# Expert rows one by one, in two half-row gathers and two rings

## The chip, the cores and the metric

The kernel runs on one core of a Trainium2 chip. The metric is the device time of one execution in microseconds (us); several executions are timed and their median is given. One execution is also recorded by the hardware profiler, and every row shown here is from that one. Engines: PE is TensorE's matmul, PEld its weight load, DVE is VectorE, ACT is ScalarE, POOL is GpSimd, SP is SyncE. "PEclk" is the share of TensorE's full clock that was granted.

## The reference

Two transformer blocks run one after the other on 512 tokens of width 1024, in float32. The part that matters here is the last layer of the second block, a retrieval of single-neuron experts. For each token, 8 heads choose 16 of 16,384 experts each, so 128 experts a token, with a softmax gate for each:

```
u   = expert_down[experts]            # (128 tokens, 8, 16, 1024)
vv  = expert_up[experts]
act = gelu(einsum("thkd,td->thk", u, hb))          # exact GELU
out = einsum("thk,thkd->td", gates * act, vv)
```

It is done for four blocks of 128 tokens. Each chosen expert costs one dot of a down row with the token, and adds one scaled up row. The rows that a token needs are known only when its ranking of keys is done.

## The kernel before

Five engine programs are written out by hand, with semaphores between them. The last stretch of the kernel handles the experts in four **chunks** of 128 tokens (c = 0 to 3). Tokens lie on the 128 partitions, so one **row** (n = 0 to 511, 128 for each chunk) means one expert for each of the 128 tokens: one indirect DMA (a gather) that reads 128 rows of the table `experts`, in which a down row and an up row of 1024 numbers each stand side by side, 8 KB for a partition.

What happens to a row n:

- `pool_gather` (GpSimd) waits until the row that last used the place has been added, and starts the gather into the place `SLOTS[slot_no[n]]` (line 216 of the rows below is its helper). Rows 0 to 255 use `NRING` = 7 places; from row 256 on, memory of the finished attention work adds five more, 12 in all.
- `dve_dots` (VectorE) waits for the landing and multiplies the first half with the tokens and sums (`ttr`, line 187; in the trace CUSTOM_DVE_ANT_0 and DVE_READ_ACCUMULATOR2_ANT).
- `act_gelu` (ScalarE, line 164) and `dve_gate` (VectorE, line 170) turn the dot into the row's weight.
- `act_diag` (ScalarE) makes a 128x128 diagonal matrix of the weight, and `pe_add` (TensorE, line 153) multiplies it with the second half of the row and accumulates in PSUM. For some rows (`own_add`: every fourth of chunks 0 and 1 from row 24 on, every sixteenth of chunks 2 and 3) VectorE adds instead (`dve_add`, line 182).

Rows go in **groups** of `GG` = 2. In each turn of its loop an engine handles group g in its first step and group g-1 in the later ones: VectorE runs `dve_dots` of g, then `dve_gate` and `dve_add` of g-1; ScalarE runs `act_gelu` of g, then `act_diag` of g-1; TensorE runs `pe_add` of g-1. After each turn `steps_of` takes some steps of other work, in every engine's program order:

- in chunk 0 and the beginning of chunk 1, the attention, delta rule and query work of the second half of the tokens (`pe_main` and the like), and the ranking of keys for the next chunk (`dve_topk`);
- later, the ranking for the next chunk alone. Chunk 3 has none.

After the last row of a chunk, `pe_finish`, `dve_finish` and `store` finish its output, while the next chunk's first groups run. The row indices of chunk c are ready when `idx_ok` says so, and `pool_gather` waits for that too.

Of the kernel before, what the change touches and what calls it, by code (L numbers as in the profile page):

```python
# [19 lines left out]
BASE = LOW + 8192 + 6144  # L20
GG = 2

# [204 lines left out]
def build(nc, t, out):  # L227
    ctx = ExitStack()
    with ctx:
# [925 lines left out]
        sm = [room(4) for _ in range(4)]  # L1155
        NRING = (WORDS - LOW - t_at[0]) // 2048
        ring_mem = [room(2048) for _ in range(NRING)]
        T = tiles(over[:, 4096:6144], 8)
# [867 lines left out]
        def dve_topk(e, c):  # L2026
# [49 lines left out]
            if c > 1:  # L2076
                e.wait_ge(*g_in.at((c - 2, 127)))
            e.copy(eidx[c % 2], ea).then_inc(*idx_ok.tick(c))
# [70 lines left out]

        GROUPS = 128 // GG  # L2150
        more = [over[:, 2048:4096], over[:, 4096:6144], over[:, 6144:8192], kv_mem[:, 0:2048], kv_mem[:, 2048:4096]]
        SLOTS = ring_mem + more
        slot_no = [n % NRING if n < 256 else (n - 256 + 256 % NRING) % len(SLOTS) for n in range(512)]
        last_use, prev = {}, []
        for n in range(512):
            prev.append(last_use.get(slot_no[n]))
            last_use[slot_no[n]] = n
        g_in = landed("expert_landed", len(SLOTS))
        g_own = signal("expert_added_own")

        def own_add(n):

            s = n % 128
            return s >= 24 and (s % 4 == 1 if n < 256 else s % 16 == 9)
# [6 lines left out]
        def pool_gather(e):  # L2171
            for n in range(512):
                c, i = n // 128, n % 128
                e.wait_ge(*idx_ok.at(c))
                if prev[n] is not None:
                    e.wait_ge(*added(prev[n]))
                e.gather(SLOTS[slot_no[n]], t["experts"], eidx[c % 2][:, i:i + 1]).then_inc(
                    *g_in.tick((c, i), slot_no[n]))

        def dve_dots(e, c, grp):  # L2180
            n = 128 * c + GG * grp
            d = dots[(n // GG) % 8]
# [33 lines left out]
        def pe_add(e, c, grp):  # L2216
            for i in range(GG):
                s_i = GG * grp + i
                n = 128 * c + s_i
                if own_add(n):  # L2220
                    continue
                if s_i == 0:
                    for u in range(2):
                        ps.claim(("acc", c, u), (u,))
                        e.wait_ge(*ps.vacant(("acc", c, u)))
                e.wait_ge(*g_in.at((c, s_i)))
                e.wait_ge(*g_diag.at(n))
                for u in range(2):
                    ins = e.mm(ps["acc", c, u], diag[turn[n] % 8], SLOTS[slot_no[n]][:, 1024 + 512 * u:1536 + 512 * u],
                               s_i == 0, s_i == 127)  # L2230
                ins.then_inc(*g_mm.tick(n))
# [75 lines left out]
        def pe_experts(e):  # L2307
            main = pe_main(e, 1)
            before_rows(main, iter(()))
            for g, (c, grp) in enumerate(ALL_GROUPS):  # L2310
                if grp == 0:
                    ranks = iter(()) if c == 3 else wait_steps(32)
                    late = pe_tok(e, 3) if c == 2 else iter(())
                steps_of(c, grp, main, ranks)
                next(late, None)
                if g:
                    pe_add(e, *ALL_GROUPS[g - 1])
                if g and grp == 0:
                    pe_finish(e, c - 1)
# [3 lines left out]
        def act_experts(e):  # L2323
# [3 lines left out]
            for g, (c, grp) in enumerate(ALL_GROUPS):  # L2327
# [4 lines left out]
                if g:  # L2332
                    act_diag(e, *ALL_GROUPS[g - 1])
                if c and grp == 4:
                    store(e, c - 1)
                steps_of(c, grp, main, ranks)
                next(late, None)
            act_diag(e, *ALL_GROUPS[-1])

        def dve_experts(e, ranks):  # L2340
# [3 lines left out]
            for g, (c, grp) in enumerate(ALL_GROUPS):  # L2344
# [7 lines left out]
                if c and grp == 1:  # L2352
                    dve_finish(e, c - 1)
                steps_of(c, grp, main, ranks)
                next(late, None)
            dve_gate(e, *ALL_GROUPS[-1])
# [128 lines left out]
def _layout(inputs):  # L2485
# [13 lines left out]
    a = {}  # L2499
# [30 lines left out]
    a["iota"] = np.ascontiguousarray(np.broadcast_to(np.arange(16, dtype=np.float32), (128, 16)))  # L2530
    a["experts"] = np.concatenate([g["peer_expert_down_2"][0], g["peer_expert_up_2"][0]], axis=1)
    d = 384 + np.arange(128)[:, None] - np.arange(512)[None, :]
# [57 lines left out]
```

## Time and profile before

| | |
|---|---|
| median of 3 runs | 3696.25 us (3692.46 to 3700.17) |
| profiled execution | 3689.87 us |
| its span, first to last instruction | 3687.9 us |
| mean granted TensorE clock | 0.930 |
| busy in the span: PE / DVE / ACT / POOL | 84% / 57% / 31% / 16% |
| gathers | 512, 536.90 MB, in 73728 packets |

Busy shares are means over stages with different limits. The expert rows begin at 2100 us of the span; what bounds each stage is read from that stage. A chain of waits follows the work that ended last back from the end, at each step to what released it. "DMA" in it is the time from the issue of a transfer to its landing. A DMA share near 1 means that the 16 DMA engines were never idle.

### The profile page before, as it was taken

To read this page: it belongs to the slowest core of one execution; us is meant where nothing else is said; L and a number is where in the kernel's file an instruction comes from. 1 tells how busy PE (TensorE), PEld (TensorE's weight loads), DVE (VectorE), ACT (ScalarE), POOL (GpSimd) and SP (SyncE) were. 2 spreads that over 40 slices of the span, in tenths; PEclk is the share of its full clock that TensorE was granted. 3 is DMA by queue.
4 is the path that set the end of the run, shared out by engine and by line. 5 is a ranking of instruction groups with operands and counts; after the bars stand their busy time and mean duration, and the time that the engine had idled before them with its cause. 6 is when DMAs were issued, how large, how long until landed. Compare 5 with 4: busy or idle time off the path is not lost.

```text
span 3687.9 us, 33721 instructions
## 1 busy us (share of the span) xinstructions
PE 3092.1 (84%) x12138; PEld 2135.9 (58%) x12138; DVE 2120.4 (57%) x4048; ACT 1129.1 (31%) x2097; POOL 598.1 (16%) x540
## 2 busy tenths in 40 slices
PE   6989999798777989998889778887896667777777
PEld 4868887586555868886678634664572222223222
DVE  6654443776555354432552797685537868855554
ACT  3242222443444242223732344622221111111111
POOL 0000000000000000000000022233333344444442
PEclk9999999898888999998999888998998779999999
DMA  6534444242111434442203466878999999999997
GB/s 220 188 113 149 143 143 137 75 143 74 40 46 40 137 98 143 136 139 89 101 18 113 163 250 223 323 283 319 373 338 351 353 348 421 422 421 421 421 422 316
DMA packets 147540, 797.76 MB, mean 216 GB/s; under 512 B 16304, under 2 KB 18480, under 8 KB 81712
## 3 DMA queue, kind: packets, MB, share of 16 engines
q0 software_dynamic: 73728, 536.90, 37.0%
q1 hardware_dynamic: 69840, 251.69, 21.1%
q10 hardware_dynamic: 3808, 7.02, 0.5%
q8 instruction: 98, 1.61, 0.2%
q14 instruction: 66, 0.54, 0.0%
HBM read 793.46 MB, written 2.10 MB: 216 GB/s over the span
## 4 chain that ended last, share of the span: by engine, by line
PE 62%; DMA 19%; DVE 11%; ACT 4%; issue 3%; POOL 0%; DVEq 0%; SPq 0%; ACTq 0%
PE psum L153 61%; DMA tail<-in_experts,tail 19%; DVE tail L187 3%; ACT arena L164 2%; DVE arena L182 2%; DVE tail L170 1%; ACT L164 1%; DVE tail L182 1%; PE psum L158 1%; DVE tail L193 1%; DVE region L170 1%; ACT region L164 1%; DVE tail L190 1%; DVE rounded L182 0%; DVE arena L177 0%
## 5 line engine op out<-in xcount | busy, mean ns | idle before, releaser
L153 PE MATMUL psum<-tail,arena 128*128 128x512 f32 (+2 forms) x3652 | 1333.2, 519 | 336.6 <-ACT arena L164 309.1
L153 PE MATMUL psum<-rounded,rounded 128*128 128x512 f32 x5496 | 1293.6, 396 | 40.1 <-DVE rounded L182 27.3
L153 PEld LDWEIGHTS psum<-tail,arena 128*128 128x128 f32 x3652 | 713.8, 204 | 916.6 <-issue 852.4
L153 PEld LDWEIGHTS psum<-rounded,rounded 128*128 128x128 f32 x5496 | 1036.5, 190 | 280.1 <-issue 56.2
L187 DVE CUSTOM_DVE_ANT_0 tail<-tail 128x1024 f32<-128x1024 f32 x512 | 623.2, 1225 | 471.5 <-DMA tail<-in_experts,tail 469.2
L216 POOL DMA_INDIRECT tail<-in_experts,tail x512 | 578.0, 1129 | 1923.9 <-DVE tail L199 949.5
L170 DVE TENSOR_TENSOR rounded<-arena,rounded 128x1024 fp32r<-128x1024 f32 (+2 forms) x285 | 316.5, 1111 | 346.6 <-ACT rounded L164 346.5
L164 ACT ACTIVATE rounded<-arena 128x1024 fp32r<-128x1024 f32 (+2 forms) x317 | 291.8, 939 | 446.1 <-DVE arena L170 238.9
L164 ACT ACTIVATE tail<-tail 128x2 f32<-128x2 f32 (+1 forms) x288 | 64.1, 223 | 1131.9 <-DVE tail L187 1124.5
L153 PE MATMUL psum<-arena 128*128 128x1 f32 (+3 forms) x792 | 199.8, 378 | 81.4 <-ACT arena L164 48.7
L164 ACT ACT_TABLE_LOAD x180 | 230.9, 1283 | 11.7 <-PE psum L153 6.4
L164 ACT ACTIVATE arena<-psum 128x256 f32<-128x256 f32 (+2 forms) x210 | 97.3, 479 | 435.3 <-PE psum L153 435.0
L182 DVE SCALAR_TENSOR_TENSOR arena<-arena 128x512 f32<-128x512 f32 (+1 forms) x294 | 212.2, 724 | 21.7 <-ACT arena L164 10.9
L153 PEld LDWEIGHTS psum<-arena 128*128 128x128 f32 x792 | 127.9, 206 | 133.9 <-issue 82.6
L170 POOL TENSOR_TENSOR region<-region 128x256 f32<-128x256 f32 x24 | 19.9, 831 | 1130.4 <-DVE region L170 1130.4
L153 PE MATMUL psum<-tail 128*128 128x128 f32 (+4 forms) x888 | 139.2, 304 | 29.3 <-DVE tail L182 23.7
L164 ACT ACTIVATE arena<-arena,tail 128x128 f32<-128x128 f32 x446 | 154.6, 387 | 0.0
L153 PEld LDWEIGHTS psum<-tail 128*128 128x128 f32 (+2 forms) x888 | 109.2, 187 | 60.1 <-DVE tail L182 33.5
L170 DVE TENSOR_TENSOR arena<-psum,arena 128x512 f32<-128x512 f32 (+1 forms) x88 | 41.5, 475 | 168.2 <-PE psum L153 167.9
L182 DVE SCALAR_TENSOR_TENSOR arena<-psum,arena 128x511 f32<-128x511 f32 (+3 forms) x112 | 79.7, 712 | 71.3 <-ACT arena L164 43.8
L164 ACT ACTIVATE arena<-arena 128x512 f32<-128x512 f32 (+3 forms) x138 | 80.8, 598 | 91.6 <-DVE arena L170 29.3
L153 PE MATMUL psum<-region 128*64 128x128 f32 (+2 forms) x560 | 79.0, 362 | 33.7 <-DVE region L170 32.8
(82 smaller groups left out, 1556.2 us busy)
## 6 DMA issues: line engine op xcount, KB each, us to landing
arena<-in_ada SPq DMA_DIRECT2D x136, 512.0 KB, 3.9
arena<-in_fin SPq DMA_DIRECT2D x88, 512.0 KB, 4.2
arena<-in_win SPq DMA_DIRECT2D x56, 512.0 KB, 3.3
arena<-in_fout SPq DMA_DIRECT2D x32, 512.0 KB, 4.0
arena<-in_mxbc SPq DMA_DIRECT2D x32, 512.0 KB, 4.0
arena<-in_pq SPq DMA_DIRECT2D x32, 512.0 KB, 5.1
arena<-in_ain SPq DMA_DIRECT2D x24, 512.0 KB, 4.7
arena<-in_mz SPq DMA_DIRECT2D x16, 512.0 KB, 3.8
```

The lines of the kernel that those rows point to most:

```text
L153: return self.e.matmul(o, a, b, start=start, stop=stop, skip_group_check=skip)
L158: return self.e.transpose(o, a, ident)
L164: return self.e.activation(o, a, func, bias=bias, scale=scale)
L170: return self.e.tensor_tensor(o, a, b, op)
L182: return self.e.scalar_tensor_tensor(out=o, in0=a, scalar=s, in1=b, op0=op0, op1=op1)
L187: return self.e.tensor_tensor_reduce(o, a, b, 1.0, 0.0, ALU.mult, ALU.add, total)
L190: return Unissued() if self.e is None else self.e.max(o, a)
L193: return Unissued() if self.e is None else self.e.max_index(o, m, a)
L216: return self.e.indirect_dma_start(out=o, out_offset=None, in_=table, in_offset=bass.IndirectOffsetOnAxis(ap=rows, axis=0))
```

## The change

The table `experts` is split in two, `down` and `up`, of 4 KB rows. Each row n is now fetched by two gathers, first the down half, then the up half, into places of 1024 numbers of their own. Down places are used again when the row's dot is done (`g_dot`), up places when the row has been added. Up to row 255 there are 6 down places and 8 up places, cut out of the same memory as the 7 whole places; from row 256 on, 10 down places (in the memory of the finished attention work) and all 14 of the ring for up. `dve_dots` waits for the down half, `pe_add` and `dve_add` for the up half. `GG` becomes 1, so dots, GELU, gate and adds go row by row; the steps of other work come at odd groups, which keeps them at one turn for every two rows.

```diff
-GG = 2
+GG = 1
...
-        g_in = landed("expert_landed", len(SLOTS))
+        at_kv = [3584 + 1024 * i for i in range(4)]
+        at_over = [9728 + 1024 * i for i in range(6)]
+        at_ring = [RING + 1024 * i for i in range(2 * NRING)]
+        DOWN = [at_ring[0:6], at_kv + at_over]
+        UP = [at_ring[6:], at_ring]
+        last_use, down_of, up_of, down_prev, up_prev = {}, [], [], [], []
         for n in range(512):
-            prev.append(last_use.get(slot_no[n]))
-            last_use[slot_no[n]] = n
+            late, m = (1, n - 256) if n >= 256 else (0, n)
+            down_of.append(DOWN[late][m % len(DOWN[late])])
+            up_of.append(UP[late][m % len(UP[late])])
+            for a, before, read in ((down_of[n], down_prev, "dot"), (up_of[n], up_prev, "sum")):
+                before.append(last_use.get(a))
+                last_use[a] = n, read
...
             for n in range(512):
                 c, i = n // 128, n % 128
                 e.wait_ge(*idx_ok.at(c))
-                if prev[n] is not None:
-                    e.wait_ge(*added(prev[n]))
-                e.gather(SLOTS[slot_no[n]], t["experts"], eidx[c % 2][:, i:i + 1]).then_inc(
-                    *g_in.tick((c, i), slot_no[n]))
+                for table, prev, at, landing, a in (("down", down_prev[n], down(n), down_in, down_no[down_of[n]]),
+                                                    ("up", up_prev[n], up(n), up_in, up_no[up_of[n]])):
+                    if prev is not None:
+                        m, read = prev
+                        e.wait_ge(*(g_dot.at(m) if read == "dot" else added(m)))
+                    e.gather(at, t[table], eidx[c % 2][:, i:i + 1]).then_inc(*landing.tick((c, i), a))
...
-                s = SLOTS[slot_no[n + i]]
-                e.wait_ge(*g_in.at((c, GG * grp + i)))
-                e.ttr(s[:, 0:1024], s[:, 0:1024], htk[c % 2], d[:, i:i + 1]).then_inc(*g_dot.tick(n + i))
+                s = down(n + i)
+                e.wait_ge(*down_in.at((c, GG * grp + i)))
+                e.ttr(s, s, htk[c % 2], d[:, i:i + 1]).then_inc(*g_dot.tick(n + i))
...
-                e.wait_ge(*g_in.at((c, s_i)))
+                e.wait_ge(*up_in.at((c, s_i)))
...
-                v, g = SLOTS[slot_no[n]][:, 1024:2048], dots[(n // GG) % 8][:, i:i + 1]
+                v, g = up(n), dots[(n // GG) % 8][:, i:i + 1]
                 e.wait_ge(*g_act.at((c, grp)))
+                e.wait_ge(*up_in.at((c, GG * grp + i)))
...
-                steps_of(c, grp, main, ranks)
-                next(late, None)
+                if grp % 2:
+                    steps_of(c, grp // 2, main, ranks)
+                    next(late, None)
```

## Rows read from the trace of the kernel before

**Rows 1.** Busy time by stretch, microseconds and (count); then clock, DMA share, rate.

```profile
core 0: us, PE busy (x) PEld busy (x) DVE busy (x) ACT busy (x) POOL busy (x), PEclk, DMA share, GB/s
2100.00:2611.00 511.00, 417.39 (x1557) 262.28 (x1555) 370.61 (x846) 194.11 (x370) 145.82 (x128) 0.89 0.77 290
2611.00:2735.00 124.00, 113.29 (x424) 73.18 (x425) 55.98 (x108) 31.85 (x94) 38.47 (x35) 0.97 0.94 352
2735.00:3017.00 282.00, 192.81 (x417) 86.70 (x415) 205.47 (x465) 41.97 (x139) 107.26 (x93) 0.83 0.93 346
3017.00:3333.00 316.00, 234.91 (x499) 94.82 (x500) 227.49 (x534) 50.73 (x184) 145.95 (x128) 0.94 1.01 418
3333.00:3654.00 321.00, 234.38 (x507) 93.41 (x506) 174.00 (x332) 48.45 (x185) 140.47 (x128) 0.96 1.01 421
```

**Rows 2.** Chain of waits by line, of 2100 to 2611 and 2735 to 3017.

```profile
by line: PE psum L153 40.4%; DMA tail<-in_experts,tail 23.3%; issue 7.0%; DVE tail L187 6.6%; DVE tail L182 3.4%; DVE tail L170 3.1%; DVE tail L193 2.9%; DVE tail L190 2.1%; DVE tail L205 1.6%; ACT arena L164 1.6%; PE psum L158 1.5%; DVE ta
...
by line: DMA tail<-in_experts,tail 42.9%; PE psum L153 35.0%; issue 7.3%; DVE tail L187 6.3%; ACT arena L164 2.2%; DVE tail L170 2.0%; DVE tail L182 1.8%; POOL tail L216 0.8%; DVE tail L193 0.6%; DVE tail L190 0.5%; DVE tail L196 0.3%; DVE 
```

**Rows 3.** Waits of VectorE's dots, same two stretches: total us, times, longest.

```profile
DVE tail L187 <- DMA tail<-in_experts,tail: 96.2, 52, 9.1
...
DVE tail L187 <- DMA tail<-in_experts,tail: 69.1, 54, 3.2
```

**Rows 4.** All gathers (line 216): ns min/median/max, first and last start.

```profile
L216 POOL DMA_INDIRECT tail<-in_experts,tail x512: 935/941/3064, 2100.3 to 3651.5; - x171
```

**Rows 5.** Timeline of GpSimd from the first gather: start, us, idle before.

```profile
2100.31 1.11 POOL L216 DMA_INDIRECT tail<-in_experts,tail  x1 [949.48 <-DVE tail L199]
2101.72 0.94 POOL L216 DMA_INDIRECT tail<-in_experts,tail  x1 [0.30 <-issue]
...
2107.95 0.94 POOL L216 DMA_INDIRECT tail<-in_experts,tail  x1 [0.30 <-issue]
```

**Rows 6.** DMA queues of 20 to 30, then of 3100 to 3600.

```profile
DMA packets 1121, 4.09 MB, mean 409 GB/s; under 512 B 122, under 2 KB 122, under 8 KB 1121
...
q1 hardware_dynamic: 1121, 4.09, 102.7%
...
DMA packets 29135, 210.69 MB, mean 421 GB/s; under 512 B 3233, under 2 KB 3233, under 8 KB 3489
...
q0 software_dynamic: 28830, 209.97, 101.0%
...
tail<-in_experts,tail POOLq DMA_INDIRECT x198, 18.8
```

**Rows 7.** Timeline of 3317.4 to 3321: two gathers and a dot.

```profile
3317.58 0.94 POOL L216 DMA_INDIRECT tail<-in_experts,tail  x1 [2.10 <-PE psum L153]
...
3318.42 1.23 DVE L187 CUSTOM_DVE_ANT_0 tail<-tail 128x1024 f32<-128x1024 f32 x1 [1.11 <-DMA tail<-in_experts,tail]
3319.29 1.16 POOL L216 DMA_INDIRECT tail<-in_experts,tail  x1 [0.78 <-PE psum L153]
3319.57 0.08 DVE L187 DVE_READ_ACCUMULATOR2_ANT tail<- 128x1 f32 x1
```

**Rows 8.** Chain of waits, 2180 to 2192: from a gather's start to its dot.

```profile
2183.14 5.54 DMA tail<-in_experts,tail
```

**Rows 9.** Groups by line and form from 2100 on: busy us, mean ns.

```profile
L187 DVE CUSTOM_DVE_ANT_0 tail<-tail 128x1024 f32<-128x1024 f32 x512 | 623.2, 1225 | 471.5 <-DMA tail<-in_experts,tail 469.2 <-ACT arena L164 1.2
...
L170 DVE TENSOR_TENSOR tail<-tail 128x2 f32<-128x2 f32 x256 | 40.0, 156 | 0.2 <-ACT tail L164 0.2
L170 DVE TENSOR_TENSOR tail<-tail 128x2048 f32<-128x2048 f32 x15 | 34.4, 2291 | 0.3
...
L164 ACT ACTIVATE tail<-tail 128x2 f32<-128x2 f32 x256 | 52.1, 203 | 1124.5 <-DVE tail L187 1124.5
```

More of the change, by code:

```diff
@@ L1156, in build @@
         NRING = (WORDS - LOW - t_at[0]) // 2048
+        RING = t_at[0]
         ring_mem = [room(2048) for _ in range(NRING)]
@@ L2076, in dve_topk @@
             if c > 1:
-                e.wait_ge(*g_in.at((c - 2, 127)))
+                for landing in (down_in, up_in):
+                    e.wait_ge(*landing.at((c - 2, 127)))
             e.copy(eidx[c % 2], ea).then_inc(*idx_ok.tick(c))
@@ L2150, in build @@
         GROUPS = 128 // GG
[L2151 to L2154, printed above, removed]
-        for n in range(512):
-            prev.append(last_use.get(slot_no[n]))
-            last_use[slot_no[n]] = n
-        g_in = landed("expert_landed", len(SLOTS))
+        at_kv = [3584 + 1024 * i for i in range(4)]
[4 more added lines that the diff above has]
+        last_use, down_of, up_of, down_prev, up_prev = {}, [], [], [], []
+        for n in range(512):
+            late, m = (1, n - 256) if n >= 256 else (0, n)
[4 more added lines that the diff above has]
+                last_use[a] = n, read
+        down_no = {a: i for i, a in enumerate(DOWN[0] + DOWN[1])}
+        up_no = {a: i for i, a in enumerate(at_ring)}
+        down_in = landed("down_landed", len(down_no))
+        up_in = landed("up_landed", len(up_no))
+        down = lambda n: tail[:, down_of[n]:down_of[n] + 1024]
+        up = lambda n: tail[:, up_of[n]:up_of[n] + 1024]
         g_own = signal("expert_added_own")
@@ L2225, in pe_add @@
                         e.wait_ge(*ps.vacant(("acc", c, u)))
-                e.wait_ge(*g_in.at((c, s_i)))
+                e.wait_ge(*up_in.at((c, s_i)))
                 e.wait_ge(*g_diag.at(n))
                 for u in range(2):
-                    ins = e.mm(ps["acc", c, u], diag[turn[n] % 8], SLOTS[slot_no[n]][:, 1024 + 512 * u:1536 + 512 * u],
+                    ins = e.mm(ps["acc", c, u], diag[turn[n] % 8], up(n)[:, 512 * u:512 * u + 512],
                                s_i == 0, s_i == 127)
@@ L2333, in act_experts @@
                     act_diag(e, *ALL_GROUPS[g - 1])
-                if c and grp == 4:
+                if c and grp == 8:
                     store(e, c - 1)
-                steps_of(c, grp, main, ranks)
-                next(late, None)
+                if grp % 2:
+                    steps_of(c, grp // 2, main, ranks)
+                    next(late, None)
             act_diag(e, *ALL_GROUPS[-1])
@@ L2353, in dve_experts @@
                     dve_finish(e, c - 1)
-                steps_of(c, grp, main, ranks)
-                next(late, None)
+                if grp % 2:
+                    steps_of(c, grp // 2, main, ranks)
+                    next(late, None)
             dve_gate(e, *ALL_GROUPS[-1])
@@ L2530, in _layout @@
     a["iota"] = np.ascontiguousarray(np.broadcast_to(np.arange(16, dtype=np.float32), (128, 16)))
-    a["experts"] = np.concatenate([g["peer_expert_down_2"][0], g["peer_expert_up_2"][0]], axis=1)
+    a["down"] = g["peer_expert_down_2"][0]
+    a["up"] = g["peer_expert_up_2"][0]
     d = 384 + np.arange(128)[:, None] - np.arange(512)[None, :]
```

## The prediction

> **What bounds the kernel now.** The diff touches the stretch with the expert rows, from the first gather at 2100.31 us [rows 5] to the end, so I read the table by stage first [rows 1]. Its five stretches are chunk 0 (128 rows in 511 us, 3.99 us a row), the first 35 rows of chunk 1 (124 us, 3.54 a row), its other 93 rows (282 us, 3.03 a row), chunk 2 (316 us, 2.47 a row) and chunk 3 (321 us, 2.51 a row). In the last two the reader is to see a DMA share of 1.01 at 418 and 421 GB/s: a row is 128 x 8192 bytes, 1.049 MB, and at 421 GB/s that is 2.491 us. There the transfers set the pace. In chunk 0 nothing is full: 290 GB/s, TensorE busy 417.4 us of 511 (82%), VectorE 370.6 (73%).
>
> Then the chain of waits [rows 2]. In chunk 0, 23.3% of it (119 us) is time between the issue of a gather and its landing; in the rest of chunk 1, 42.9% (121 us). The list of waits [rows 3] says who pays: VectorE stood still before its dots for 96.2 us in chunk 0 and 69.1 us in the rest of chunk 1. Up to row 256 the few places hold things up: a gather starts only when TensorE has added the row seven places earlier.
>
> **Edit 1, the rings, chunk 0.** Before, a place holds a whole row from its gather to its add, and dots and adds go by groups of two. When VectorE waits for the second row of a group, that group and the one before hold four of the seven places, so three more rows can be under way. After, a down place is free when its dot is done (6 places) and an up place when its row is added (8 places). While VectorE waits for row n+1, TensorE has added row n-1, so up places reach to row n+7 and down places to row n+6: five more rows. At 4 us a row that is 20 us of cover instead of 12, against 5.54 us from issue to the start of the dot with an empty queue [rows 8]. I let two thirds of the 96.2 us go, 64 us; the ends are all of it down to TensorE's 417.4 us (94 us) and a third (32 us). Groups of one add 64 gate multiplies on VectorE, 64 x 0.156 = 10 us [rows 9], which I charge in full, and 64 GELUs on ScalarE, 64 x 0.203 = 13 us, at nothing: ScalarE is busy 194 of 511 us; without that cover they would cost the 13. The steps of the other half's work still come once every two rows, since they are taken at odd groups only. Chunk 0: -54 us, between -94 and -22.
>
> The first 35 rows of chunk 1 have TensorE busy 113.3 of 124 us: -8, between -11 and 0.
>
> **Edit 2, twice as many gathers.** Seven gathers in a row that wait for nothing start 1.246 us apart (2101.72 to 2107.95, five intervals: 0.94 busy and 0.30 between) [rows 5]. That is the same for any row length if it goes by the 128 indices, which both versions have; the trace has no gather of another length, and I take it unchanged. Two a row are 2.49 us of GpSimd for each row, where one row now has 1.25. GpSimd, half idle until now, becomes as slow as the transfers.
>
> It can be slower. The gather at 3317.58 takes its 0.94 us though a dot starts within it at 3318.42, and that dot takes its usual 1.23 [rows 7]. But the gather at 3319.29, which starts inside this dot, takes 1.16: it ends 0.88 us after the dot's result is read at 3319.57. So a gather that starts while VectorE multiplies two tiles of SBUF waits until that is done, and otherwise neither disturbs the other. By busy time over count [rows 1] the mean gather is 1.14, 1.10, 1.15, 1.14 and 1.10 us in the five stretches, 0.16 to 0.21 above the undisturbed 0.941 [rows 4].
>
> The Trainium skill (SBUF — State Buffer, Who interferes with whom) says that VectorE with two SBUF inputs and a GpSimd instruction that reads SBUF exclude each other, and that whichever starts first has the port for its whole instruction. The trace agrees in one direction only: the dot at 3318.42 was not held up by the gather under way. By the rule in full a row would cost two gathers and a dot one after the other; that is the last rival below.
>
> **The new waits.** GpSimd waits for a dot before a down gather and for an add before an up gather; behind a held up gather stands the next row's down gather, which is how the five rows above are bounded, so it is in the 64 us. VectorE's own adds wait for the up half: it is issued 1.25 us after its down half, and before the own add come that row's dot (1.23 us), the next dot and a gate multiply, so I charge nothing; if it came late, the next dot would stand behind it for at most those 1.25 us. TensorE waits for up instead of the whole row, no later than now. The finish of a chunk comes after row 1 instead of row 3, so VectorE may wait there for the last adds, three times some 4 us (two rows of TensorE); the halves landed by then cover it.
>
> **Edit 3, rows of 4 KB.** The only stretch in which 4-KB packets fill the DMA engines is that of 20 to 30 us: 409 GB/s at a share of 102.7%; the 8-KB packets of chunks 2 and 3 make 421 GB/s at 101.0% [rows 6]. A row then takes 2.491 x 421/409 = 2.56 us: the floor after row 256.
>
> **The pace after row 256.** Below is the floor, 2.56. In step: a half lands 5.54 - 2.49/2 = 4.3 us after its gather starts [rows 8], its dot runs then for 1.23 us, and the gather that starts inside goes on 1.10 after the dot's start. So the down gather of row n+2 starts 4.3 + 1.1 = 5.4 us after that of row n: 2.70 a row. With chunk 3's mean delay of 0.16 on both gathers: 2 x (1.246 + 0.16) = 2.81. From above, if starts fall anywhere: a dot blocks 1.10 of some 2.76 us, by 0.55 on the mean, 0.22 a gather, 2.93 a row. I take 2.76, between the two middle ones.
>
> Now the last gather starts at 3651.5 [rows 4], 255 intervals of 2.488 after 3017. At 2.76 they take 69 us more. Against that, the last row now lands 18.8 us after its issue, behind a queue [rows 6]; when GpSimd is no faster than the transfers no queue builds, and it lands after about 4.3: -14. The ranking in chunk 2 has some five multiplies of 128x2048 at 2.29 us each [rows 9], of which I charge 1 us each: +5. Together +60. At 2.56 without the five it is 18 - 14 = +4, at 2.93 113 - 14 + 5 = +104.
>
> The rest of chunk 1: 93 rows at 2.80 (between 2.70 and 2 x (1.246 + 0.21) = 2.91) instead of 3.03 are -22, between -44 (floor) and -10 (2.93). VectorE stays below that pace: 205.5 us and 46 x 0.156 over 93 rows, 2.29 a row.
>
> **Sum.** -54 - 8 - 22 + 60 = -24 us, on the profiled execution's 3689.87 us (span 3687.9 and 2.0 around it): 3666. That execution lies 6.4 us under the median of the runs, 3696.25, which the change should move as much: 3672.
>
> **The rivals.**
> 1. Gathers and dots fall in step and the 4-KB floor is all that remains. For it: twice 1.246 is below 2.56, and a dot of 1.23 fits between two starts. Against it: any shift costs up to 1.1 us and GpSimd has no slack to regain it. -54 - 8 - 44 + 4 = -102: 3594.
> 2. Slower: GpSimd's delayed starts in chunks 2 and 3. At 2.93 a row, -54 - 8 - 10 + 104 = +32: 3728. It decides the sign from 2.85 a row, where 255 x (2.85 - 2.488) - 14 + 5 = 84 eats all that is gained before; that is a mean delay of 0.18 us a gather, and rows 1 have 0.16 to 0.21. Against it: there TensorE's adds time the starts, here the dots do.
> 3. The deeper rings do little in chunk 0, because the chain there goes mostly through TensorE (40.4%) and VectorE, and a landing that is no longer waited for is replaced by them: -22 + 0 - 11 + 60 = +27: 3723. Against it: 96.2 us of VectorE's own waiting.
> 4. Gather and dot exclude each other wholly: 2 x 0.94 + 1.23 = 3.11 a row, 255 x 0.62 - 14 + 5 = +150 late, +7 in the rest of chunk 1, -62 before: +95: 3791. Rows 7 speak against it.
>
> **How the numbers follow.** A measurement of this kernel tells about 0.2% (7.4 us) from no change. Chances: the forecast 0.44 (its own range -55 to +5, 3641 to 3701), rival 1 0.18, rival 2 0.20, rival 3 0.13, rival 4 0.05. Faster: 0.36 of the forecast, rival 1 and 0.03 of the others, 0.57. Same: 0.06 of the forecast and 0.04 of rivals 2 and 3, 0.10. Slower: 0.33. The range goes from rival 1 past rivals 2 and 3, with the late pace's upper bound on top of a smaller early gain: 3595 to 3755. Only rival 4 and both early bounds together lie outside.
>
> **What would show it.** Right: chunk 0 in 450 to 470 us with VectorE's wait for landings about 30 us; after row 256, GpSimd busy over 80%, a DMA share of 0.9 to 0.95, 2.7 to 2.8 us a row, landings near 4.5 us instead of 18.8; gathers again of 0.94 us or ending 0.88 after a dot. The DMA share at 1.0 and 409 GB/s would show rival 1; mean gathers of 1.16 and more, rival 2; chunk 0 near 500 us, rival 3; dots longer than 1.23 us or begun late behind a gather, rival 4. The prediction is wrong at its root if a gather of 4-KB rows does not take 0.94 us.

## The result and the profile after

The changed kernel takes 3768.67 us (3763.14 to 3778.92, 4 runs), the kernel before 3696.64 (3692.46 to 3700.17, 4 runs): a ratio of 1.0199 [1.0174, 1.0223]. It is slower by 1.7 to 2.2%, outside the predicted range and with the other sign. The profiled execution of after took 3778.92 us, its span 3777.0, 89.1 us above that of before. It lies 10.3 us above the median of its runs, and the profiled one of before 6.8 below the 3696.64, so 17 of the 89.1 us come from the two executions that were recorded; the medians differ by 72.

By stage, with the columns of [rows 1] (the stretches end where the same rows end):

```profile
2100.00:2608.00 508.00, 418.83 (x1564) 261.69 (x1563) 373.13 (x909) 207.27 (x436) 287.63 (x257) 0.90 0.81 292
2608.00:2732.00 124.00, 113.02 (x423) 72.63 (x422) 63.52 (x138) 35.69 (x116) 77.81 (x75) 0.97 0.97 371
2732.00:3007.00 275.00, 191.85 (x430) 86.44 (x429) 203.37 (x507) 51.43 (x184) 201.31 (x182) 0.82 0.94 347
3007.00:3388.00 381.00, 254.56 (x510) 99.80 (x508) 237.67 (x609) 66.02 (x252) 273.67 (x256) 0.87 0.93 355
3388.00:3762.00 374.00, 262.60 (x513) 101.72 (x514) 179.47 (x397) 62.45 (x252) 266.60 (x257) 0.88 0.95 361
```

The reader is to see that the first two chunks hardly moved, and that chunks 2 and 3 take 381 and 374 us where they took 316 and 321. The DMA share there is no longer 1.0, and GpSimd is busy 72 and 71% of the time, with a pause of 0.30 us behind each gather on top.

From a chunk's first gather to the next one's (chunk 3: to its last gather), in us:

| kernel | chunk 0 | 1 | 2 | 3 | last gather to end |
|---|---|---|---|---|---|
| before | 510.7 | 406.2 | 315.8 | 318.5 | 36.4 |
| after | 505.3 | 398.9 | 381.5 | 371.2 | 17.4 |
| difference | -5.4 | -7.3 | +65.7 | +52.7 | -19.0 |

With a first gather 2.4 us later these make the 89.1. Against the kernel before, everything lost is lost after row 256.

The chain of waits by line, chunk 0 and chunk 3:

```profile
by line: PE psum L153 48.2%; issue 12.0%; DVE tail L187 10.3%; DVE tail L170 6.8%; DVE tail L193 3.8%; DVE tail L190 3.1%; DVE tail L205 2.4%; DVE tail L196 2.1%; ACT arena L164 2.0%; DVE tail L182 1.9%; DMA tail<-in_down,tail 1.2%; ACT L16
...
by line: POOL tail L216 41.2%; issue 29.0%; PE psum L153 9.3%; another core or an unknown queue 9.2%; DMA tail<-in_down,tail 5.0%; DVE tail L187 4.0%; ACT arena L164 1.4%; DVE tail L170 0.7%; POOLq L229 0.3%; DVEq L148 0.1%; ACT tail L164 0
```

In chunk 0 the 23.3% between issue and landing [rows 2] fell to 1.2%, as predicted, and TensorE's share rose from 40.4% to 48.2%; late, GpSimd's gathers have the largest share and transfers 5.0%. The waits of VectorE in chunk 0 (in total, times, longest):

```profile
DVE tail L170 <- PE psum L153: 29.6, 13, 6.1
DVE tail L170 <- ACT tail L164: 25.2, 11, 6.1
...
DVE tail L170 <- PE psum L158: 6.7, 1, 6.7
...
DVE tail L187 <- DMA tail<-in_down,tail: 1.5, 1, 1.5
```

The 96.2 us before dots [rows 3] are 1.5; at line 170 VectorE now waits 29.6 + 25.2 + 6.7 = 61.5 us, where it waited 12.0. Line 170 is the helper of all its multiplies. By shape (busy us, mean ns, then the idle time before them and what ended it):

```profile
L170 DVE TENSOR_TENSOR tail<-tail 128x1 f32<-128x1 f32 x123 | 19.3, 157 | 23.9 <-ACT tail L164 21.0 <-issue 2.9
L170 DVE TENSOR_TENSOR tail<-psum,tail 128x512 f32<-128x512 f32 x25 | 16.8, 687 | 20.8 <-PE psum L153 13.7 <-PE psum L158 6.7 <-issue 0.2
L170 DVE TENSOR_TENSOR tail<-tail,psum 128x512 f32<-128x512 f32 x22 | 13.8, 682 | 13.8 <-PE psum L153 11.0 <-issue 2.8
```

The gate multiplies are those of 128x1: 21.0 of the 61.5 us, for ScalarE's GELUs, where they waited for nothing before. Most of the rest stands before multiplies of the other half's work, for results of TensorE in PSUM. All waits of VectorE in chunk 0 over 0.15 us are 125 us together, and were 130: they moved and hardly shrank. The gathers, as in [rows 4]:

```profile
L216 POOL DMA_INDIRECT tail<-in_down,tail x512: 932/938/2548, 2102.7 to 3758.4; - x171
L216 POOL DMA_INDIRECT tail<-in_up,tail x512: 932/937/3532, 2104.1 to 3759.6; - x171
```

The transfers of 3388 to 3762, as in [rows 6]:

```profile
DMA packets 37220, 135.11 MB, mean 361 GB/s; under 512 B 4134, under 2 KB 4134, under 8 KB 37206
...
q0 software_dynamic: 36918, 134.43, 94.6%
```

A gather of 4-KB rows takes the 0.94 us of one of 8 KB. From its start to the end of its last packet pass 5.5 us on the mean after 3050 us, where it was 14.1 before: no queue stands. GpSimd's timeline there (start, us, idle before):

```profile
3707.90 0.93 POOL L216 DMA_INDIRECT tail<-in_down,tail  x1 [0.31 <-issue]
3709.14 0.94 POOL L216 DMA_INDIRECT tail<-in_up,tail  x1 [0.30 <-issue]
3710.38 1.01 POOL L216 DMA_INDIRECT tail<-in_down,tail  x1 [0.30 <-issue]
3716.33 0.94 POOL L216 DMA_INDIRECT tail<-in_up,tail  x1 [4.94 <-remote]
3717.57 1.27 POOL L216 DMA_INDIRECT tail<-in_down,tail  x1 [0.30 <-issue]
```

One gather follows another without a break, then GpSimd stands for 4.94 us, and one of the next is held up (1.27). Over the 512 gathers of chunks 2 and 3: undisturbed 512 x (0.937 + 0.305) = 636 us, 61 us of lengthened gathers, 58 us of idle time beyond 0.305: 755, for 752.7 measured. This account is used below as "held up" and "stops".

What do the stops wait for? Rows can be counted through the trace, since it has all 512 dots and all 446 of TensorE's adds. Of the 58 us, 16 stand at two down gathers behind the finish of a chunk (10.50 and 6.11 us), and 11 at two down gathers whose dot was itself late (5.60 and 5.62). The other 30 stand at eleven up gathers, and each of these waits for an add that TensorE had ended 15.6 to 31.2 us before. The gather at 3716.33 waits for the add of row 482, ended 28.7 us before, and seven later adds were done as well. Before, a gather that waited for an add started 0.27 us after it (median of 206 after row 270).

### The profile page after: what moved, and what is told of

Its sections match the earlier page's. It is cut to its first block, busy times and chain, and to the rows that moved or that the text cites. A ratio compares the mean times of both kernels' runs of the same rounds, so it can differ in the third digit from the quotient of the medians.

```text
span 3777.0 us, 35205 instructions
## 1 busy us (share of the span) xinstructions
PE 3125.5 (83%) x12138; PEld 2141.4 (57%) x12138; DVE 2134.1 (57%) x4304; ACT 1181.3 (31%) x2353; POOL 1127.1 (30%) x1052
## 4 chain that ended last, share of the span: by engine, by line
PE 58%; DVE 15%; POOL 10%; issue 8%; ACT 4%; another core or an unknown queue 3%; DMA 2%; DVEq 0%; SPq 0%; POOLq 0%; ACTq 0%
PE psum L153 57%; POOL tail L216 10%; DVE tail L187 4%; ACT arena L164 2%; DVE tail L170 2%; DVE arena L182 2%; DVE tail L193 1%; DMA tail<-in_down,tail 1%; DVE tail L190 1%; ACT L164 1%; DVE tail L196 1%; DVE region L170 1%; PE psum L158 1%; ACT region L164 1%
## 5 line engine op out<-in xcount | busy, mean ns | idle before, releaser
L153 PE MATMUL psum<-tail,arena 128*128 128x256 f32 (+2 forms) x3652 | 1360.7, 525 | 374.2 <-issue 213.1
L216 POOL DMA_INDIRECT tail<-in_down,tail x512 | 553.1, 1080 | 1234.5 <-DVE tail L199 949.5
L216 POOL DMA_INDIRECT tail<-in_up,tail x512 | 553.9, 1082 | 265.9 <-issue 151.5
L164 ACT ACTIVATE tail<-tail 128x1 f32<-128x1 f32 (+3 forms) x544 | 114.1, 212 | 951.9 <-DVE tail L187 541.4
L164 ACT ACTIVATE arena<-arena,tail 128x128 f32<-128x128 f32 x446 | 174.0, 391 | 112.0 <-remote 55.9
L170 DVE TENSOR_TENSOR tail<-tail 128x1 f32<-128x1 f32 (+5 forms) x555 | 137.1, 248 | 111.1 <-ACT tail L164 60.0
```

The lines of the kernel that those rows point to most:

```text
L153: return self.e.matmul(o, a, b, start=start, stop=stop, skip_group_check=skip)
L164: return self.e.activation(o, a, func, bias=bias, scale=scale)
L170: return self.e.tensor_tensor(o, a, b, op)
L216: return self.e.indirect_dma_start(out=o, out_offset=None, in_=table, in_offset=bass.IndirectOffsetOnAxis(ap=rows, axis=0))
```

## The experiments

Stage times are taken as in the table above. Ratios are to the kernel before in the same job.

**Groups of one alone** (the kernel before, with whole rows and one gather):

```
-GG = 2
+GG = 1
...
-                steps_of(c, grp, main, ranks)
-                next(late, None)
+                if grp % 2:
+                    steps_of(c, grp // 2, main, ranks)
+                    next(late, None)
```

> The kernel before with groups of one row (and steps at odd groups, the store at group 8), rows whole and by one gather as before. Theory (GpSimd): the loss after row 256 comes from two gathers a row, so here chunks 2 and 3 go back to the transfers' 2.49 us a row (about 637 us from the first gather of chunk 2 to the last, against 753 in the changed kernel), and the whole is within 15 us of the kernel before, 3680 to 3700. Rival (groups): handling rows one by one, with twice the small instructions and the finish of a chunk two rows earlier, is what costs; then this kernel carries most of the 72 us, 3740 or more.

Measured: 3630.54 us, 0.9837 [0.9821, 0.9853]. Chunks 494.0, 365.5, 310.8, 321.1. A gain of 60 us that neither theory had, two thirds of it in chunk 1. So the whole loss, and more, belongs to the halves.

**Halves alone** (the changed kernel with `GG = 2` and the old places of the steps):

> The changed kernel with groups of two rows again (steps and store at their old places); two gathers a row and two rings stay. Theory (GpSimd): chunks 2 and 3 stay at 2.85 to 2.95 us a row, the whole at 3755 to 3790. Rival (groups): most of the loss goes, 3720 or less.

Measured: 3745.14 us, 1.0141 [1.0124, 1.0158]. Chunks 476.9, 399.0, 375.1, 365.7: with pairs the rings do gain 34 us in chunk 0, and the late loss is there without groups of one. The time is 10 us under the theory's range. Held up 79 us, stops 27.5.

**Dots with one input** (of the changed kernel; the product with the token is left out):

```
-                e.ttr(s, s, htk[c % 2], d[:, i:i + 1]).then_inc(*g_dot.tick(n + i))
+                e.red(d[:, i:i + 1], s, ALU.add).then_inc(*g_dot.tick(n + i))
```

> The changed kernel, whose dots are replaced by a sum over the down half alone (the product with the token is left out), so that VectorE reads one tile of SBUF where it read two; its length should stay near 1.2 us. Theory (GpSimd's starts are held up by VectorE's two-operand instructions): gathers take 0.94 us except beside own adds, the 60 us by which gathers of chunks 2 and 3 were longer than 0.937 fall to under 15, the pace comes near 2.56 us a row and the whole to 3700 to 3730. Rival (the pace is lost to waits for places and other stalls, and delayed starts only fill time that GpSimd would wait anyway): gathers get shorter but the time stays within 15 us of 3769.

Measured: 3751.04 us, 1.0163 [1.0146, 1.018]. The time lies between theory and rival: held up fell from 61 to 12.6 us, but the stops rose from 58 to 83.

**Finish two rows later** (of the changed kernel):

```
-                if c and grp == 1:
+                if c and grp == 3:
```

> The changed kernel with the finish of a chunk after row 3, as in the kernel before, instead of after row 1. At rows 257 and 385 VectorE stood still for some 25 us in the finish while TensorE worked through its turns. Theory: GpSimd ran on into free places meanwhile and lost only the 10.5 and 6.1 us that it then waited for a dot, so at most 15 us are to be had, 3755 to 3769. Rival (these two stops of 29 us between dots are the loss): 50 us less, about 3720.

Measured: 3746.33 us, 1.0155 [1.0135, 1.0176], 22 us less: between the two. Held up 72 us, stops 26.

**A second gather without halves or rings** (groups of one, whole rows, and a useless gather of 16 rows of 64 B):

```
                 e.gather(SLOTS[slot_no[n]], t["experts"], eidx[c % 2][:, i:i + 1]).then_inc(
                     *g_in.tick((c, i), slot_no[n]))
+                if n >= 12:
+                    e.wait_ge(*extra_in.at(n - 12))
+                e.gather(scrap[n % 12][0:16, :], t["few"], eidx[c % 2][0:16, i:i + 1]).then_inc(*extra_in.tick(n, n % 12))
```

> Groups of one with whole rows and one gather (3630.5 us), and behind each row's gather a second, useless one: 16 indices of 64 B rows into scrap memory. So two gathers a row, but no rings, no 4-KB rows, and 160 + 16 packets a row instead of 144. Theory (the second gather is the loss: GpSimd has no slack, each held-up start and stop is lost): if a gather of 16 indices costs the 0.94 + 0.30 us of one of 128, chunks 2 and 3 take 350 to 375 us each instead of 311 and 321, 3700 to 3750 in all; if it is cheaper, the loss falls with its price, and below 0.6 us a piece nothing is lost. Rival one (the loss is that of the smaller rows, 4 KB at a lower rate): within 15 us of 3630. Rival two (signals between engines come late when gathers are many: in the changed kernel ScalarE's GELU starts up to 6.7 us after the dot that it waits for, 48 times over 0.5 us after 3000 us, and never in the one with groups of one alone): dozens of GELUs over 0.5 us late here too.

Measured: 3762.81 us, 1.0169 [1.0137, 1.02], within 6 us of the changed kernel and 13 above the theory's range. Its gathers (ns min/median/max):

```profile
L216 POOL DMA_INDIRECT tail<-in_experts,tail x512: 945/952/2564, 2102.3 to 3755.0; - x171
L216 POOL DMA_INDIRECT tail<-in_few,tail x512: 842/850/2713, 2103.8 to 3756.3; - x171
```

Its chunks 2 and 3, by stretch:

```profile
3014.00:3389.00 375.00, 252.58 (x512) 98.11 (x511) 236.90 (x610) 65.90 (x253) 264.27 (x257) 0.87 0.94 360
3389.00:3757.00 368.00, 256.01 (x507) 96.22 (x506) 177.23 (x395) 61.24 (x247) 264.88 (x256) 0.89 0.95 366
```

A gather of 16 rows of 64 B keeps GpSimd 0.85 us, nearly as long as one of 128 rows of 8 KB, and the late stage is that of the changed kernel within 4% in every column. The second gather alone makes the loss; rival one falls. It costs before row 256 too: chunks 0 and 1 take 502.0 and 409.5 us, 8 and 44 more than with groups of one alone.

**The same with 128 indices** (`[0:16, ...]` becomes `[0:128, ...]`):

> The same with 128 indices of 64 B in the useless gather: GpSimd has the changed kernel's 2 x 1.246 = 2.49 us a row, and the DMA engines 288 packets a row as there, half of them small. Theory (GpSimd without slack): chunks 2 and 3 at 350 to 375 us each, 3700 to 3750 in all, GpSimd busy over 70% there, fewer than two rows outstanding. If the small packets cost the DMA engines much, their share stays at 1.0 and a queue stands; then the time is theirs and tells nothing of GpSimd. Rival one (4-KB rows): no more than the small packets' own time. Rival two (late signals go with the number of packets): GELUs over 0.5 us late here, and none with 16 indices.

Measured: 3764.25 us, 1.018 [1.0148, 1.0213]; chunks 2 and 3 take 374.4 and 366.4, within the theory's range, the whole lies 14 us above it. The trace has the 128 small rows in 16 packets of 512 B, so both kernels have 176 packets a row, and the number of packets was not varied between them (the changed kernel has 288). GELUs that start over 0.5 us after their dot, after 3000 us, occur in both, 13 and 5 times, against rival two.

**One input and pairs** (halves alone, and the sum in place of the product):

> Two halves a row, groups of two, and the dots replaced by a sum over the down half alone, which reads one tile of SBUF (the product with the token is left out). Groups of two left GpSimd 27.5 us of stops in chunks 2 and 3 and 79 us of held-up gathers; one input took the held-up gathers from 61 to 12.6 us. Theory (the two add up): 636 + 28 + 13 = 677 us for chunks 2 and 3 instead of 741, 3680 us in all (3665 to 3700), near the 655 of the 4-KB floor. Rival (a start that isn't held up only reaches the next stop sooner, as in the run with groups of one, where 48 us less of the one gave 25 us more of the other): over 3720.

**One input and the later finish** (of the changed kernel; the product left out here too):

> Changed kernel with the one-input dots and the finish of a chunk two rows later. Theory (stops at the finish and held-up starts are separate losses): 3751 - 22 = 3729 us or less, GpSimd's idle time in chunks 2 and 3 under 60 us. Rival (stops of 4 to 6 us in which nothing is seen to be waited for make up the time again): 3740 to 3755, with idle time about 80 us.

Measured, in this order: 3716.02 us, 1.0058 [1.004, 1.0077], and 3754.88 us, 1.016 [1.0139, 1.0181]. Held up 11 and 12 us; stops 83 and 91. Both theories missed, and the rival of the second came out: most of what is taken from the held-up gathers comes back as stops. The timeline of the first shows what a stop is. ScalarE's diagonals:

```profile
3447.43 0.40 ACT L164 ACTIVATE arena<-arena,tail 128x128 f32<-128x128 f32 x1 [2.31 <-remote]
3452.27 0.40 ACT L164 ACTIVATE arena<-arena,tail 128x128 f32<-128x128 f32 x1 [4.44 <-PE psum L153]
```

TensorE's adds in the same stretch (four matmuls, x4, are a row):

```profile
3440.43 3.68 PE L153 MATMUL psum<-tail,arena 128*128 128x512 f32 x8 [1.44 <-issue]
3447.98 2.81 PE L153 MATMUL psum<-tail,arena 128*128 128x512 f32 x4 [3.87 <-issue]
3452.82 8.58 PE L153 MATMUL psum<-tail,arena 128*128 128x512 f32 x16 [2.04 <-issue]
```

The diagonal at 3452.27 waits for the add that last read its place, eight adds back. TensorE's last add ended at 3450.79, and it then stood, itself waiting for this diagonal. The trace has five signals of TensorE between 3452.25 and 3452.49, 0.06 us apart, though an add takes 1.7 us and more: they were made earlier and arrived together. GpSimd's gather of 3452.51, after 2.73 us of standing, followed them.

In the changed kernel the same is seen on VectorE's signals. Three dots of VectorE's timeline, and where the last one's result is read:

```profile
3523.64 1.23 DVE L187 CUSTOM_DVE_ANT_0 tail<-tail 128x1024 f32<-128x1024 f32 x1 [1.19 <-issue]
...
3526.21 1.22 DVE L187 CUSTOM_DVE_ANT_0 tail<-tail 128x1024 f32<-128x1024 f32 x1 [1.26 <-DMA tail<-in_down,tail]
...
3528.76 1.23 DVE L187 CUSTOM_DVE_ANT_0 tail<-tail 128x1024 f32<-128x1024 f32 x1 [1.14 <-issue]
3529.91 0.08 DVE L187 DVE_READ_ACCUMULATOR2_ANT tail<- 128x1 f32 x1
```

ScalarE's GELUs of these three rows, the last of them behind a diagonal that also stood:

```profile
3527.23 0.20 ACT L164 ACTIVATE tail<-tail 128x1 f32<-128x1 f32 x1 [2.40 <-remote]
...
3531.43 0.20 ACT L164 ACTIVATE tail<-tail 128x1 f32<-128x1 f32 x1 [2.40 <-DVE tail L187]
3536.43 0.40 ACT L164 ACTIVATE arena<-arena,tail 128x128 f32<-128x128 f32 x1 [4.79 <-remote]
3536.73 0.19 ACT L164 ACTIVATE tail<-tail 128x1 f32<-128x1 f32 x1
```

The dots' results are there at 3524.87, 3527.44 and 3529.99; the trace has their signals at 3527.21, 3531.41 and 3536.34. ScalarE starts 0.02 us behind the first two of these and 0.39 behind the third.

VectorE waits for late signals of its own as well. Two steps of the ranking, the second of which needs the first one's result:

```profile
3089.97 0.29 DVE L190 MAX8 tail<-tail 128x8 f32<-128x128 f32 x1
3096.73 0.09 DVE L193 MATCH_VALUE_LOAD tail<-tail 128x8 f32 x1 [6.48 <-remote]
```

The first ends at 3090.26, its signal is recorded at 3096.71. The same happens from 3184.31 to 3191.35, and behind these two stand the two late dots of the account above.

**A second gather at every second row** (the useless gather is skipped where `n % 2 == 0`):

> Groups of one, whole rows, and the useless gather of 16 small rows at every second row only. GpSimd then needs (2 x 1.246 + 1.246) / 2 = 1.87 us a row, and the transfers 2.49. Theory (what is lost is GpSimd's slack): with a quarter of the time left over, held-up starts and stops are made up, the queue stands again, chunks 2 and 3 take 311 to 325 us each, 3630 to 3650 in all. Rival (each added gather costs its share): half of the 132 us, 3690 to 3700.

Measured: 3636.14 us, 0.9846 [0.9813, 0.9878]. Chunks 2 and 3:

```profile
2960.00:3274.00 314.00, 234.76 (x498) 90.60 (x499) 229.31 (x594) 63.38 (x245) 214.07 (x194) 0.94 1.01 418
3274.00:3598.00 324.00, 244.99 (x508) 89.30 (x506) 178.23 (x395) 61.15 (x247) 210.35 (x192) 0.96 1.02 420
```

Transfers at 1.01 again, GpSimd busy 68 and 65%: 256 more gathers cost some 6 us, 512 cost 132. As the theory had it.

**Work on GpSimd without gathers** (groups of one, whole rows):

```
                     *g_in.tick((c, i), slot_no[n]))
+                for k in range(2):
+                    if n or k:
+                        e.wait_ge(*work.at(2 * n + k - 1))
+                    e.copy(scrap, const.rearrange("p a n -> p (a n)")[:, 0:216]).then_inc(*work.tick(2 * n + k))
```

> Groups of one, whole rows, one gather, and behind each gather two useless copies of 128x216 on GpSimd instead of a second gather (their duration is not known; the only other work of GpSimd here, 128x256 with two inputs, took 0.83 us). No more gathers, landings or packets. Theory (slack): it depends on GpSimd's time for a row alone: under some 2.2 us nothing is lost against 3630; at 2.5 us and more chunks 2 and 3 take at least that by 128, with stops on top. Rival (late signals between engines are what stops GpSimd, and they come with many gathers): at 2.5 us a row no GELU starts over 0.5 us late, TensorE's signals arrive within 0.3 us of its matmuls, and the pace is GpSimd's own time plus held-up starts, without stops of 4 to 6 us.

Measured: 3702.33 us, 1.0025 [1.001, 1.0041], 72 us above groups of one alone. GpSimd's groups (busy, mean ns, idle before):

```profile
L199 POOL COPY tail<-arena 128x216 f32<-128x216 f32 x1024 | 645.4, 630 | 35.0
L216 POOL DMA_INDIRECT tail<-in_experts,tail x512 | 588.8, 1150 | 1251.5 <-DVE tail L199 949.5 <-PE psum L153 229.1 <-issue 10.2
```

Its chunks 2 and 3, by stretch:

```profile
2999.00:3345.00 346.00, 247.54 (x512) 92.58 (x511) 263.40 (x610) 75.78 (x253) 317.56 (x385) 0.94 0.98 390
3345.00:3672.00 327.00, 244.40 (x506) 89.34 (x504) 208.32 (x394) 73.25 (x247) 299.13 (x381) 0.96 1.01 409
```

GpSimd is busy 92 and 91%, with 2.70 and 2.56 us a row; no GELU is over 0.5 us late, no signal of TensorE over 0.3, and it has 2 us of stops in the two chunks together, as the rival had it. A full GpSimd costs 42 us in chunks 2 and 3 (673.8 against 631.9); two gathers a row cost 111 there (742.5). The two kernels are not matched in GpSimd's undisturbed time for a row, so the comparison is a rough one.

**Halves up to row 255, whole rows after** (halves alone, with the twelve whole places from row 256 on):

```
+                    if n >= 256:
+                        if table == "up":
+                            a = down_of[n]
+                            e.gather(tail[:, a:a + 2048], t["experts"], eidx[c % 2][:, i:i + 1]).then_inc(
+                                *down_in.tick((c, i), down_no[a]))
+                        continue
```

> Two halves and two rings up to row 255, whole rows of 8 KB by one gather in twelve places from row 256 on, groups of two. Theory (two gathers cost only where the transfers set the pace; with 4 us a row the rings gain): chunks 0 and 1 as in the run with halves and pairs (477 and 399 us), chunks 2 and 3 as before (316 and 319), 3690 - 34 - 7 = 3650, between 3640 and 3660. Rival (the 34 us in chunk 0 were paid back by the later stages' start): above 3675.

Measured: 3644.76 us, 0.9859 [0.9822, 0.9896]. Chunks 478.5, 399.1, 313.5, 318.5: as expected. At 3.1 to 3.7 us a row the rings gain more than the second gather costs. The second gather is not free there: with groups of one it alone took 44 us in chunk 1 (above).

**Two rows behind** (groups of one, whole rows; `ALL_GROUPS[g - 1]` becomes `[g - 2]` for the gate, diagonal and add, the finish at `grp == 3`):

> Groups of one with whole rows, but the gate multiply, the diagonal and the add of a row run two rows behind its dot instead of one, and the finish at the fourth row. With groups of one VectorE waits 50 us in chunk 0 before gate multiplies, for ScalarE's GELU of the row before, which stands behind other work (10 us with pairs). Theory (that wait is what ate the rings' gain in chunk 0): the wait falls to under 15 us, chunk 0 takes 455 to 475 us instead of 494, 3600 to 3615 in all. Rival (TensorE's chain sets chunk 0 and takes up what VectorE no longer waits): chunk 0 within 8 us of 494, 3622 to 3638.

Measured: 3686.68 us, 0.9982 [0.9967, 0.9998], 56 us slower than one row behind, against both. Chunk 0 takes 526.2 us, chunk 1 389.3. VectorE's waits in chunk 0:

```profile
DVE tail L187 <- DMA tail<-in_experts,tail: 50.8, 24, 6.6
DVE tail L170 <- PE psum L153: 45.1, 26, 5.9
```

The expectation took all waits at line 170 for those of the gate. The gate multiplies (128x1) waited 17.3 us with one row behind and wait 0.6 here, so the theory's first half held; but the waits for TensorE's results grew, and that for landings is back (17.1 with one row behind). So the gate's wait is not what holds chunk 0. A place is held one row longer here, which fits that groups of one gain because places come free sooner; no run varies that alone.

**Two gathers a row, spaced** (the second gather as above, of 16-B rows, and from row 256 on a copy on GpSimd behind each gather, of 128x16 and of 128x80):

```
+            e.copy(pad[k % 2], const.rearrange("p a n -> p (a n)")[:, 0:16]).then_inc(*work.tick(k))
```

> Two gathers a row as in the run with 16 small rows (now of 16 B), and from row 256 on a copy of 128x16 on GpSimd behind each gather, so that gathers follow each other at 1.4 to 1.5 us instead of 1.25, 2.8 to 3.0 us a row. Theory (TensorE's and VectorE's signals come late because gathers follow each other without a pause): fewer late signals, fewer stops, so that the added time is in part made up: chunks 2 and 3 within 10 us of the 375 and 368 without the copies. Rival (late signals go with the number of gathers for a row, whatever the spacing): as many stops, and the copies' time on top, 400 us and more a chunk.

> The same with copies of 128x80, 0.2 us or so each, gathers 1.5 to 1.7 us apart, 3.0 to 3.4 us a row. Theory: no GELU over 0.5 us late, TensorE's signals within 0.3 us, no stops, and the pace is GpSimd's own time with held-up starts, 390 to 440 us a chunk. Rival: stops as before on top of it, over 440.

Measured: 3896.7 us, 1.0556 [1.0527, 1.0585], and 3938.8 us, 1.067 [1.0642, 1.0698]. GpSimd's timeline of the first:

```profile
3316.13 0.20 POOL L199 COPY tail<-arena 128x16 f32<-128x16 f32 x1
3316.50 0.98 POOL L216 DMA_INDIRECT tail<-in_experts,tail  x1 [0.16 <-issue]
3317.49 0.20 POOL L199 COPY tail<-arena 128x16 f32<-128x16 f32 x1
3317.86 0.88 POOL L216 DMA_INDIRECT tail<-in_few,tail  x1 [0.16 <-issue]
3318.74 1.28 POOL L199 COPY tail<-arena 128x16 f32<-128x16 f32 x1
```

The times were mis-sized: 445.6 and 437.1 us for chunks 2 and 3, 466.3 and 459.0 with the longer copies, since a copy of 0.20 us is held up to 1.28 and more. But the question is answered: as many gathers a row, no idle time of GpSimd beyond 0.3 us in either run's two chunks, no GELU over 0.5 us late, no signal of TensorE late in 198, and 1 in 192. Late signals come with gathers 1.25 us apart and not with as many a row at 1.7 us on the mean (in the changed kernel the mean is 1.47, with the stops). Whether it is the missing pause or the rate isn't told apart, nor whether it is the gathers or their landings, whose number goes with theirs in every run.

## Why the prediction was wrong, step by step

**Where the difference lies.** The forecast was -24 us, the profiled executions differ by +89. Of these 113 us, 71 lie before row 256 (-84 forecast, -13 measured), 39 after it (+60 and +99), and 2 before the first gather.

**What bounds the kernel.** Right: late, the transfers set the pace before, and after the change GpSimd does.

**Edit 1, chunk 0: -54, measured -5.** The step that failed is that two thirds of VectorE's wait for landings would come out of the time. The wait went, as predicted, but VectorE then waited elsewhere: 125 us in all, where it was 130, 61.5 of them at line 170, for TensorE's results and for GELUs. GELUs were charged at nothing; VectorE waited 21.0 us for them before gate multiplies. That is rival 3. The parts don't add: rings with pairs gained 34 and 32 us (two runs), groups of one with whole rows 17, both together 5. The small second gather took 6 to 10 of those 17 us (four runs); the rest is not settled, and the wait of the gate alone, which the run with two rows behind removed, is not the reason.

**Chunk 1: -30, measured -7.** All but its first 35 rows were to run at GpSimd's pace, 2.80 a row. GpSimd's own time came out so (2.79 a row over the chunk, pauses included), but 42 us of idle time stand beside it, 12 of them at gathers that start over 0.5 us after the dot or add that they wait for. That term was put at nothing, as it was for the rows after 256. Groups of one with whole rows gained 41 us in this chunk; the second gather, without halves or rings, took 30 to 44 back in four runs. What groups of one bring by themselves, 60 us in all with whole rows, was not priced apart.

**Edit 2, the price of a gather: right.** 0.94 us and 0.30 between, whatever the row; even 16 rows of 64 B cost 0.85.

**Edit 3, the floor of 4-KB rows:** it did not bind. The transfers' share is 0.93 and 0.95 and no queue stands. The median distance from one down gather to the next is 2.57 us, near the floor of 2.56, but it is GpSimd that sets it.

**The late pace: 2.76, measured 752.7 / 256 = 2.94.** The sum had 2.49 and 0.27 for held-up gathers. Measured are 2.48, 0.24 held up, and 0.23 of stops. So the term on which the argument turned was sized right (stretches of five rows and more without a stop ran at 2.73), and a term was missing, put at nothing: 58 us in which GpSimd stands. The prediction looked for waits that the program makes longer, and found cover for each; it didn't ask what becomes of any stop, of whatever cause, once there is no slack. Before, GpSimd had half its time to catch up, and a row landed 14 us after its issue, behind a queue; after, a stop is lost for good. Late chunks and drain cost +99 us instead of +60. The stops are of two kinds: at the finish of a chunk (29.7 and 29.4 us between two dots at rows 257 and 385, of which GpSimd stood 10.5 and 6.1; a later finish gave back 22 us), and late signals, which account for some 41 of the 58 us.

**Rival 2** had the size (+104 late at 2.93) with half of the mechanism: its held-up starts of 0.22 us a gather measured 0.12, and the stops, which it doesn't have, made up the rest. That its pace agrees is luck. **Rival 1** failed on both terms, 61 us held up and 58 of stops. **Rival 4** did not occur: the median dot takes 1.224 us, 1.227 before. That a sum with one input holds up no gather is what the Trainium skill says (SBUF — State Buffer, Who interferes with whom: an instruction of VectorE with at most one SBUF input, outside its 2-port modes, doesn't contend with GpSimd); the trace agrees, 61 us against 12.6. The 420 gathers that start inside such a sum take 0.937 us on the mean and 0.947 at the most; the 522 of the changed kernel that start inside a dot or an own add take 1.19. It helped little, since a start that isn't held up only leads to the next stop sooner.

**What is shown, what isn't.** Shown: the second gather alone makes the loss (+132 us on groups of one; by the profiles a third of it before row 256); it costs some 6 us where GpSimd keeps a quarter of its time by the undisturbed price (1.87 of 2.49 us a row); a full GpSimd without more gathers costs some 40% of the late loss (42 of 111 us, roughly); but for single ones, signals come late, and GpSimd stops for it, only where gathers follow each other at 1.25 us. Open is why the signals are late, and whether the recorder has a part in it. TensorE's clock falls as well (0.87 and 0.88 late, 0.94 and 0.96 before): at half clock an add of a row takes 3.75 us (at 3524.98, granted 0.5) instead of 1.96 (at 3529.18, granted 1.0), so that TensorE is behind after a stop. The run with the longer copies had a clock of 0.89 in chunk 3 and no stop, so a low clock alone doesn't make them, at its 3.6 us a row at least; no run separates clock and stop at 2.9.

The best kernel of the study is groups of one with whole rows, 0.9837 of the kernel before.

## What to carry to other kernels

Before splitting a transfer, count what its issue costs the engine that issues it: here the same for any length, and two a row brought an engine that had half its time free to the pace of the transfers. An engine that is brought to the pace of the bound pays for every stop of every other engine, so price its slack, not only its sum: a quarter of its time free was enough here, none was 2.9 us a row instead of 2.5. And a wait that is taken away is a gain only if no other wait takes its place: look at the sum of an engine's waits. Groups of one row with whole rows gained more (60 us) than halves and rings up to row 255 (47), with less changed.

## What was not expected of the hardware

- A gather of 16 rows of 64 B takes 0.850 us of GpSimd, one of 128 rows of 64 B 0.947, of 4 KB 0.938, of 8 KB 0.941 (medians). 128 rows of 64 B travel as 16 packets of 512 B.
- With gathers 1.25 us apart, signals arrive late, and several at once 0.06 us apart: in the changed kernel VectorE's up to 7.6 us after the instruction that made them, even those for VectorE itself, and gathers of GpSimd start up to 31 us after the add that they wait for. ScalarE's 179 signals recorded there after 3000 us are none of them late. After 3000 us, recorded signals of TensorE's adds over 0.3 us behind the add that ended last before them: 95 of 165 in the changed kernel, 77 of 210 with the small second gather, 3 of 213 with it at every second row, none of 246 with copies instead. Many signals are missing from the traces of these kernels (326 of 446 adds' signals are there in the changed kernel, all 446 with copies), so the counts are rough.
- A small copy on GpSimd is held up by dots as a gather is, and loses more: 0.374 us at the median for 128x216, and 0.90 on the mean for the 456 that start inside a dot or an own add (gathers of the kernel before: 0.941 and 1.28).
